# A projection in five column groups, the root of the norm applied at eviction, and the first rows turned raw as they land

**Trace summary.** One profiled execution on the slowest core, in us unless ns is written; L12 is line 12 of the kernel. 1 busy time (PEld: TensorE's weight loads), 2 busy tenths in 40 slices (PEclk: granted clock), 3 DMA queues, 4 the chain that ended last, 5 costly groups with the idle time before them and its releaser, 6 DMA issues.

```text
span 821.6 us, 12232 instructions
## 1 busy us (share of the span) xinstructions
PE 809.4 (99%) x4451; PEld 680.6 (83%) x4451; DVE 565.8 (69%) x827; ACT 427.6 (52%) x722; POOL 55.9 (7%) x97
## 2 busy tenths in 40 slices
PE   7999999999999999999999999999999999999996
PEld 7997767877898888888899877677778988888885
DVE  6667767867676766666767677688775676666773
ACT  6455765664354444433564476558544554433442
POOL 2430000000010000000013100000000100000000
PEclk9999999999999999999999999999999999999999
DMA  8976653554357555666556757345344575666541
GB/s 278 228 235 203 182 180 105 143 175 161 110 158 231 171 181 181 202 204 203 173 154 194 243 170 209 101 152 162 109 158 147 182 226 183 204 204 192 179 140 51
DMA packets 85658, 145.12 MB, mean 177 GB/s; under 512 B 5036, under 2 KB 54448, under 8 KB 85616
## 3 DMA queue, kind: packets, MB, share of 16 engines
q1 hardware_dynamic: 82912, 137.12, 52.0%
q0 software_dynamic: 2496, 7.36, 3.4%
q10 hardware_dynamic: 208, 0.08, 0.0%
HBM read 143.49 MB, written 1.05 MB: 176 GB/s over the span
## 4 chain that ended last, share of the span: by engine, by line
PE 94%; DVE 3%; ACT 1%; POOL 1%; DMA 0%; issue 0%; POOLq 0%; ACTq 0%
PE bank_w L1300 14%; PE bank_w L1302 13%; PE bank_w L1301 13%; PE bank_acc L1300 8%; PE bank_acc L1301 8%; PE bank_acc L1302 8%; PE bank_w L1595 5%; PE bank_ox L1595 5%; PE bank_w L1597 3%; PE bank_ox L1597 3%; PE bank_acc L1396 2%; PE bank_ox L1426 2%; PE bank_acc L1409 2%; DVE w_lo L876 2%; DMA cst<-in_table 0%; PE bank_ox L1302 0%
## 5 line engine op out<-in xcount | busy, mean ns | idle before, releaser
L876 DVE TENSOR_TENSOR w_lo<-raw,w_hi 128x1024 fp32r<-128x1024 f32 (+1 forms) x256 | 307.6, 1243 | 56.2 <-ACT w_hi L614 55.8
L614 ACT ACTIVATE w_hi<-raw 128x1024 fp32r<-128x1024 f32 (+1 forms) x256 | 259.5, 1061 | 35.7 <-DMA raw<-in_w_gate 11.9
L1300 PE MATMUL bank_w<-w_hi,act_both 128*128 128x268 f32 (+1 forms) x512 | 178.1, 348 | 0.7 <-DVE act_both L903 0.6
L1302 PE MATMUL bank_w<-w_hi,act_both 128*128 128x268 f32 (+1 forms) x512 | 173.9, 340 | 0.0
L1301 PE MATMUL bank_w<-w_lo,act_both 128*128 128x268 f32 (+1 forms) x512 | 173.7, 339 | 0.0
L1300 PEld LDWEIGHTS bank_w<-w_hi,act_both 128*128 128x128 f32 x512 | 96.2, 188 | 16.8 <-issue 6.0
L1302 PEld LDWEIGHTS bank_w<-w_hi,act_both 128*128 128x128 f32 x512 | 96.2, 188 | 11.1
L1301 PEld LDWEIGHTS bank_w<-w_lo,act_both 128*128 128x128 f32 x512 | 96.3, 188 | 10.2 <-issue 0.5
L1300 PE MATMUL bank_acc<-w_hi,part_hi 128*128 128x512 f32 x256 | 100.2, 391 | 0.0
L1301 PE MATMUL bank_acc<-w_lo,part_hi 128*128 128x512 f32 x256 | 100.1, 391 | 0.0
L1302 PE MATMUL bank_acc<-w_hi,part_lo 128*128 128x512 f32 x256 | 99.9, 390 | 0.0
(11 more groups left out here) (197 smaller groups left out, 1173.8 us busy)
## 6 DMA issues: line engine op xcount, KB each, us to landing
raw<-in_w_ff SPq DMA_DIRECT2D x128, 512.0 KB, 4.6
raw<-in_w_gate SPq DMA_DIRECT2D x64, 512.0 KB, 4.7
raw<-in_w_in SPq DMA_DIRECT2D x32, 536.0 KB, 5.5
raw<-in_w_o SPq DMA_DIRECT2D x16, 512.0 KB, 4.6
gate_row<-in_b_gate POOLq DMA_DIRECT2D x16, 256.0 KB, 4.4
raw<-in_w_branch SPq DMA_DIRECT2D x16, 256.0 KB, 4.5
raw<-in_w_branch SPq DMA_DIRECT2D x8, 512.0 KB, 4.5
xs<-in_x SPq DMA_DIRECT2D x2, 512.0 KB, 4.2
```

Of the source, the lines that this page charges most:

```text
L614: nc.scalar.activation(half_view(w_hi, c, h), raw_half(c, h), ACT.Copy).then_inc(w_hi_ready, 1)
L876: nc.vector.tensor_tensor(half_view(w_lo, c, hf), raw_half(c, hf), f32(half_view(w_hi, c, hf)), ALU.subtract).then_inc(w_lo_ready, 1)
L1300: nc.tensor.matmul(dst, s_hi, m_hi, start=first, stop=False)
L1302: ins = nc.tensor.matmul(dst, s_lo, m_hi, start=False, stop=last)
```

**Timings so far.**

| what | value |
|---|---|
| time, median of 3 runs | 823.09 us (822.76 to 823.43) |
| profiled execution | 823.43 us, span 821.6 us |
| granted TensorE clock | 0.998 |
| busy: TensorE, VectorE, ScalarE, GpSimd | 99%, 69%, 52%, 7% of the span |
| chain of waits that ended last | TensorE 94%, VectorE 3%, ScalarE 1%, GpSimd 1% |
| idle TensorE at the start, until the identity has landed | 4.7 us |
| idle TensorE ahead of the first projection pass | 0.6 us |
| idle TensorE at the second layer's first transposes | 0.4 us |
| high part of a weight half (ScalarE), mean | 1061 ns |
| remainder of a weight half (VectorE), mean | 1243 ns |
| norm gain rows, two loads of 8 KB, issue to landing | 4.5 us |
| x, two loads of 512 KB, issue to landing | 4.2 us |

**Computes.**

```python
def rms_norm(x, g):
    y = x * lax.rsqrt(jnp.mean(x * x, axis=-1, keepdims=True) + EPS)
    return y * g

for l in range(2):
    h = rms_norm(x, norm1_g[l])
    (aq, ak, av, bq, bk, bv, cq, ck, cv, c_q, c_kv, k_rope) = jnp.split(h @ w_in[l], cuts, axis=-1)   # 1024 x 2144
    ...
    g = jax.nn.sigmoid(h @ w_gate[l] + b_gate[l])          # 1024 x 4096
    x = x + jnp.sum(g * y, axis=2) @ w_o[l]
    h2 = rms_norm(x, norm2_g[l])
    x = x + jnp.square(jax.nn.relu(h2 @ w_ff1[l])) @ w_ff2[l]
return rms_norm(x, final_g)
```

**Change tried.**

- The projection runs over five groups of columns, 512, 384, 384, 512 and 352 wide in memory order; a group's weights are two chunks of four feature blocks each.
- The rows are transposed without the inverse root. It is multiplied in where the projection and the gates leave PSUM. The scaled copies go away.
- In the first layer x comes in four loads of 256 columns, alternating with the first four weight halves. Each part is transposed ahead of the passes of the part before it. The passes of the first group run part by part, for both token tiles, with those that need the split remainder of the weights last.
- TensorE multiplies zeros from a cleared tile until x has landed, where it waited for the identity. The gains of the first norm are turned alone, the other vectors after the first group.
- At the end of the first layer's MLP the residuals are turned raw between the last passes.
- The bias rows of the gates are loaded later, and all steps tied to a chunk number move by two.

```diff
-IN_N = 8
-IN_C = IN_W // IN_N
+IN_AT = [AQ, BQ, (BQ + CQ) // 2, CQ, DCQ, IN_W]
+IN_G = len(IN_AT) - 1
+IN_N = 2 * IN_G
...
-        def in_bank(j, t, l):
-
-            return j if l and j < 2 else t
-
...
+        def in_bank(g, t, l):
+
+            return (bank_w[:, t, :] if l or g else bank_acc[:, 2 + t, :])[:, 0:in_width(g)]
+
...
-            for t in range(T):
-                sp.dma_start(xs[:, t, :], x[0, t * P:(t + 1) * P, :]).then_inc(x_landed[t], 16)
+            def load_x(q):
+
+                cols = slice(q * 256, (q + 1) * 256)
+                src = x[0].rearrange("(t p) d -> p t d", p=P)
+                sp.dma_start(xs[:, :, cols], src[:, :, cols]).then_inc(x_landed[q], 16)
...
+            for q in range(4):
+                load_x(q)
+                load_half(q // 2, q % 2, 0)
...
+            def in_evac(g, l):
+
+                act.wait_ge(in_half, l * IN_G + (g + 1))
+                if g == 0:
+                    act.wait_ge(rstd_ready, 2 * l * T + 1)
+                nc.scalar.activation(qkv[:, 0, IN_AT[g]:IN_AT[g + 1]], in_bank(g, 0, l),
+                                     ACT.Copy, scale=rstd[:, 0:1]).then_inc(in_act, 1)
...
-            square_sum(0, 0)
-            square_sum(0, 1)
-            split_hi_half(0, 0, 0)
             act.wait_ge(vec_ready, 1)
-            turned_hi_both(0, G1, 0, range(0, KD // 2))
-            split_hi_half(0, 1, 0)
-            turned_hi_both(0, G1, 0, range(KD // 2, KD))
-            split_hi(1, 0)
-            in_evac(0, 0)
+            for kc in range(0, KD, 2):
+                turned_hi_first((kc, kc + 1))
+                split_hi_half(kc // 4, kc // 2 % 2, 0)
             split_hi(2, 0)
+            split_hi(3, 0)
+            for p in range(len(PIECES_OF_FIRST)):
+                square_sum(0, p)
             for l in range(DEPTH):
                 if l:
+                    turned_hi(2 * l, G1, l, 0, range(0, KD // 2))
                     square_sum(2 * l, 0)
+                    turned_hi(2 * l, G1, l, 0, range(KD // 2, KD))
                     square_sum(2 * l, 1)
-                    scale_right(2 * l, 0)
-                    turned_hi(2 * l, G1, l, 0, range(KD))
+                    turned_hi(2 * l, G1, l, 1, range(0, KD // 2))
                     square_sum(2 * l, 2)
+                    turned_hi(2 * l, G1, l, 1, range(KD // 2, KD))
                     square_sum(2 * l, 3)
-                    in_evac(0, l)
-                    scale_right(2 * l, 1)
-                    turned_hi(2 * l, G1, l, 1, range(KD))
                     split_hi(2, l)
...
-                nc.vector.tensor_tensor(gate_slot(g // 2, 2 * t + g % 2), bank_w[:, t, :], gate_row[:, g % 2, :],
-                                        ALU.add).then_inc(gate_read, 1)
+                nc.vector.scalar_tensor_tensor(out=gate_slot(g // 2, 2 * t + g % 2), in0=bank_w[:, t, :],
+                                               scalar=rstd[:, t:t + 1], in1=gate_row[:, g % 2, :], op0=ALU.mult,
+                                               op1=ALU.add).then_inc(gate_read, 1)
 
...
+            def gains(n, bank, a, b):
+
+                dve.wait_ge(rows_turned, n)
+                nc.vector.tensor_copy(vec_all[:, a:b], bank[:, a:b]).then_inc(vec_ready, 1)
+
+            gains(1, bank_acc[:, 2, :], 0, DEPTH * KD)
             dve.wait_ge(vec_ready, 1)
-            split_lo_half(0, 0, 0)
-            turned_lo_both(0, G1, 0, range(0, KD // 2))
-            split_lo_half(0, 1, 0)
-            turned_lo_both(0, G1, 0, range(KD // 2, KD))
-            split_lo(1, 0)
+            for kc in range(0, KD, 2):
+                turned_lo_first((kc, kc + 1))
...
+                    if 0 < s <= IN_N and s % 2 == 0:
+                        dve.wait_ge(w_used, used_count(l, s - 1))
+                        if s == 2:
+                            dve.wait_ge(rstd_ready, 2 * l * T + 2)
+                        nc.vector.tensor_scalar(qkv[:, 1, IN_AT[s // 2 - 1]:IN_AT[s // 2]], in_bank(s // 2 - 1, 1, l),
+                                                rstd[:, 1:2], None, ALU.mult).then_inc(in_dve, 1)
...
                     residual(k, 0, last)
+                    split_lo_half(1, 0, l + 1)
                     residual(k, 1, last)
-                    scale_left(k, 0)
+                    split_lo_half(1, 1, l + 1)
+                    turned_lo(k, G1, l + 1, 0, range(0, KD // 2))
                     residual(k, 2, last)
-                    turned_lo(k, G1, l + 1, 0, range(0, KD // 2))
+                    turned_lo(k, G1, l + 1, 0, range(KD // 2, KD))
                     residual(k, 3, last)
-                    turned_lo(k, G1, l + 1, 0, range(KD // 2, KD))
-                    scale_left(k, 1)
                     turned_lo(k, G1, l + 1, 1, range(KD))
                     split_lo(2, l + 1)
...
-                    nc.tensor.matmul(bank_w[:, 1, 0:P], ident, ident, start=True, stop=True)
+                    nc.tensor.matmul(bank_w[:, 1, 0:P], mix[:, 0, 0:P], mix[:, 0, 0:P], start=True, stop=True)
...
-            def turn_h(l, t):
-
-                pe.wait_ge(h_ready, l * T + (t + 1))
-                turn(h, t, 2 * l, range(0, KD // 2))
-                pe.wait_ge(h_right_ready, l * T + (t + 1))
-                turn(h, t, 2 * l, range(KD // 2, KD))
+            def turn_first(q):
+
+                pe.wait_ge(x_landed[q], 16)
+                for t in range(T):
+                    turn(xs, t, 0, (2 * q, 2 * q + 1))
...
             def project_first_layer():
 
-                left, right = range(0, KD // 2), range(KD // 2, KD)
-                for hf, kcs in enumerate((left, right)):
-                    pe.wait_ge(w_lo_ready, hf + 1 + 2 * RAW)
-                    project(0, 0, 0, kcs, [2 * (kc + 1) for kc in kcs])
-                    project(0, 1, 0, kcs)
-                pe.wait_ge(in_act, 1)
-                for hf, kcs in enumerate((left, right)):
-                    pe.wait_ge(w_lo_ready, 2 + hf + 1 + 2 * RAW)
-                    project(1, 0, 0, kcs)
-                pe.wait_ge(in_dve, 1)
-                project(1, 1, 0)
+                for kc in range(0, KD, 2):
+                    half, k = divmod(kc, KD // 2)
+                    hi, lo = k_view(w_hi, half, KD // 2, 0), k_view(w_lo, half, KD // 2, 0)
+                    if kc < KD - 2:
+                        turn_first(kc // 2 + 1)
+                    toks = [slice(t * P, (t + 1) * P) for t in range(T)]
+                    pairs = [(t, u) for t in range(T) for u in range(2)]
+                    pe.wait_ge(w_hi_ready, kc // 2 + 1)
+                    pe.wait_ge(h_hi_ready, 2 * (kc + 2))
+                    for t, u in pairs:
+                        nc.tensor.matmul(in_bank(0, t, 0), act_hi[:, kc + u, toks[t]], hi[:, k + u, :],
+                                         start=kc + u == 0, stop=False)
+                    pe.wait_ge(h_lo_ready, 2 * (kc + 2))
+                    for t, u in pairs:
+                        nc.tensor.matmul(in_bank(0, t, 0), act_lo[:, kc + u, toks[t]], hi[:, k + u, :],
+                                         start=False, stop=False)
+                    pe.wait_ge(w_lo_ready, kc // 2 + 1 + 2 * RAW)
+                    for t, u in pairs:
+                        ins = nc.tensor.matmul(in_bank(0, t, 0), act_hi[:, kc + u, toks[t]], lo[:, k + u, :],
+                                               start=False, stop=kc + u == KD - 1)
+                        if kc == KD - 2 and (t, u) == (0, 1):
+                            ins.then_inc(in_half, 1)
+                    if k:
+                        ins.then_inc(w_used, 1)
 
...
             def project_next_layer(l):
 
-                left, right = range(0, KD // 2), range(KD // 2, KD)
                 base = 2 * l * 2 * KD
+                counts = [base + kc + 1 for kc in range(2 * KD)]
                 pe.wait_ge(w_lo_ready, lo_count(l, 0))
-                project(0, 0, l, lo_counts=[base + kc + 1 for kc in range(KD)])
+                project_part(0, 0, l, 0, lo_counts=counts[0:4])
+                turn_x(2 * l, 2)
                 pe.wait_ge(w_lo_ready, lo_count(l, 1))
-                project(1, 0, l, left)
-                turn_h(l, 1)
-                project(1, 0, l, right)
-                pe.wait_ge(in_act, l * IN_N + 1)
-                project(0, 1, l, lo_counts=[base + KD + kc + 1 for kc in range(KD)])
-                pe.wait_ge(in_act, l * IN_N + 2)
-                project(1, 1, l)
-
...
-                pe.wait_ge(in_dve, l * IN_N + j)
-                project(j, 1, l)
+                project_part(0, 0, l, 1, (0, 1), counts[4:6])
+                turn_x(2 * l, 3)
+                project_part(0, 0, l, 1, (2, 3), counts[6:8])
+                project_part(0, 1, l, 0, lo_counts=counts[8:12])
+                project_part(0, 1, l, 1, lo_counts=counts[12:16])
+
+            def project(g, t, l):
+
+                if l or g > 1:
+                    pe.wait_ge((in_act, in_dve)[t], l * IN_G + g)
```

(121 more changed lines are left out.)

149 lines of the change are left out of this document (70 added, 79 removed), and 6 rows, old and new, of the table X_AT.

**After the run.** New time over old: 1.013, so slower.

The changed kernel takes 834.08 us (median of 4 runs, 832.14 to 834.85) against 822.97 us before (4 runs on the same chip, 822.76 to 823.43): a ratio of 1.013, 95% interval 1.0116 to 1.0144. It is slower by 11.1 us. The forecast was 819.3 us, in a range of 816.8 to 821.4.

A forecast was written before the change was run, and what follows sets the result against it. The prediction took TensorE, busy 99% of the span, to bound the kernel; start 1.7, passes 1.6 and boundary 0.5 summed to 3.8 us saved, giving 819.3 us, range 816.8 to 821.4.

The forecast's parts named there:

- That evictions and bias loads are off TensorE's path: Whole kernel: dropping the scaled copy, evicting with the root and moving bias loads mostly lie off TensorE's path; no size given.
- that TensorE sets the pace after the first quarter of x: First layer's start: a quarter's 12 passes take 2.8 us of TensorE against 1.9 on ScalarE and about 2.1 on VectorE.
- The start: Kernel start: first pass at about 8.4 us, 3.2 earlier; 12 transposes between passes give back 1.5; net 1.7 us saved.
- The passes: Projection in both layers: regrouped passes take 46.5 us a layer against 47.3, saving 0.8 a layer, 1.6 in all.
- The boundary: Between the layers: residuals turned raw remove the 0.38 us wait for scaled rows, perhaps 0.5 us with the refill.
- The other side as forecast: First layer's start: each of four quarters of x late by 1.5 us, costing 6, ending at 825; chance of slower 0.05.

**Why the prediction was wrong.**

The main cause of the 11.1 us is a new coupling in the projection, not its arithmetic. VectorE evicts a group's second token tile behind the split of a chunk three further on, and the chunks of that stretch land late while GpSimd's two loads of the relative bias are in flight. With the eviction put back ahead of the split and these loads (with the additions that wait for them) issued after those of the gates' bias, the kernel took 823.0 us, a ratio of 0.9997 to the kernel before (0.9988 to 1.0006), against 834.1. The groups, the four loads of x and the raw transposes all stayed in. The eviction's place is what the change altered; the loads stood in nearly the same place before (28.2 us now, 29.4 then) and did no harm there, so moving them removes the pressure and does not undo a step of the change. Alone, the eviction gave 3.4 us and the loads 2.7, with a spread of the runs of about 3; both gave 11.1. Each alone left a wait of 5.4 to 5.5 us in the first layer. With the loads moved, it was the old wait, now behind VectorE's norm and split; with the eviction moved, it came one group later, behind ScalarE's eviction, which waits for the eighth chunk.

- **That evictions and bias loads are off TensorE's path, and that TensorE sets the pace after the first quarter of x.** This step failed. The prediction compared the engines' work per quarter of x (2.8 us of TensorE, 1.9 of ScalarE, 2.1 of VectorE) and stopped there. It gave a price to what was removed, and none to the new order of VectorE's queue and to the landing of the chunks behind the first two. TensorE then stood 7.7 us in the first layer's projection and 2.8 in the second's.
- **The order on VectorE.** Before, each of VectorE's evictions stood ahead of the split of its step; the change placed it at the head of the next even step, behind the split. In the second layer this alone made the loss: with only the eviction moved, the second projection took 49.8 us instead of 53.1, as before the change (49.9). ScalarE's eviction comes late in the same way: with both moves made, it ended the last long wait, of 3.0 us, and began 6.5 us after its bank was done. It was left in its place in every run, so what its order costs is open.
- **The landings.** A load needs its raw buffer, which is free when VectorE has made the remainder two chunks earlier, and the second half of the seventh chunk was issued at 28.4 us, among GpSimd's loads, and landed 10.1 us later. The kernel before had a load as slow (10.2 us) in the same stretch without a wait of TensorE. There a chunk was worked for 5.9 us before the next was needed; now the second chunk of a group is needed a quarter of a group after the first. That this burst of demand is why the slow load now shows is argued, not tried by itself.
- **The start.** Forecast 3.2 us earlier for the first pass, and 1.7 net, with 1.5 given back to 12 transposes between the passes; measured 4.0 earlier (7.56 against 11.59 us), and about 3.3 at column 512. The mechanism was right and the size low: four transposes between passes cost 0.35 us and not 0.49 (they start at 10.43 us, the next pass at 10.78). But the lead was lost at once: the fourth chunk's second half was issued at 17.4 us, landed at 22.1, and TensorE stood 1.87 us for it. In no run was that wait under 1.2 us, except where products of the identity, which nobody reads, were put into it. A faster start moves a wait unless the loads behind it are also faster.
- **The passes.** Forecast 0.8 us a layer. A 384-column pass takes 0.174 us, as drawn on the line, and with both moves made the second projection takes 48.3 us against 49.9, 1.6 less. Its passes alone can account for 0.8 of that.
- **The boundary and the rest.** Forecast 0.5 us. The stretch from the first gate to the second projection is 1.8 us shorter, and the last one 1.1. The wait of 0.38 us for the scaled rows is gone, as forecast; the rest of the first gain, and what shortened the last stretch, were not traced.
- **The clock.** Not in the forecast at all. The waits brought three stretches of 3.4 us at 1.2 GHz, 5.1 us of work in all. With TensorE kept busy through the waits the kernel took 831.3 us with a mean clock of 0.999 and not 0.992: about 3 us of the loss went with the clock, with a spread of the runs as large.
- **The other side as forecast** (825 us, by every quarter of x coming late) named the wrong place: from the first pass at 7.56 us to the last of the four quarters TensorE stood in no wait above 0.2 us. The loss lay behind them.

Even with both moves the change gains nothing. It wins 4.5 us: 1.8 from the first gate to the second projection, 1.6 in that projection and 1.1 behind it. They pay for a first projection that reaches the gates 4.1 us later (64.2 against 60.1), with waits of 1.7 and 3.0 us and one stretch of half clock. With ScalarE's square sums of x moved into a gap as well, the gates began at 61.2 us, but the second projection took 50.8 us, and the time was still 823.0 us. Whether more raw buffers would turn that into a gain was not tried.

**What to carry to other kernels.**

When a change regroups work, write down for each engine the order of its queue around the new groups, and ask of every instruction that frees a bank or a buffer what it now stands behind; an eviction belongs ahead of a split whose load may be late. Ask also when the next load can be issued, and add its measured landing, the slow one (here 10 us, not the median of 4.5) where another queue is active. A critical chain names one tie of several: where two are of like length, undoing either may give little (about 3 us each here) and undoing both gives all (11.1).

**What the runs showed of the hardware.**

- Beside four additions on GpSimd (0.9 us each, one after the other) one subtraction on VectorE with two operands in SBUF took 5.3 us instead of 1.2. With the additions nine microseconds later it took 1.2 us again. The Trainium skill, in "SBUF — State Buffer", section "SBUF: two separate sides", says that VectorE and GpSimd share one pair of ports as an exclusive lock, for a VectorE operation with two SBUF inputs against a GpSimd operation that reads SBUF, and that the loser is fully blocked. The run agrees that VectorE is held. It says also that whoever starts first has the pair; here the record has the subtraction start first, at 46.6 us against 47.27, and it was held through all four additions, to end 1.1 us behind the last. Whether it had the ports before then, the record does not tell: GpSimd was issuing loads until the additions began. In the kernel before, the same pair of operations met otherwise: the subtraction, begun at 49.0 us during the first addition (from 48.6), took 2.0 us, and one of the four additions 1.95 us in its turn, which agrees with the rule.
- A weight half of 512 KB took 10.1 us from issue to landing with GpSimd's loads of the relative bias in flight. The halves for the gates and the MLP took 4.8 and 4.5 us (medians). With the bias loads moved away the four halves of that stretch took 7.1 us instead of 9.9, so these loads are a part of the slowness and not all of it.
- TensorE's granted clock fell to half after waits of 1.87, 5.13 and 2.59 us, at the first passes behind the wait and not in it, for 3.4 us each. After the wait of 5.4 us that was left when the eviction alone was moved, it was at half for 6.8 us. After waits of 1.69, 1.82 and 1.85 us at the same place in other runs it stayed full, so the length of the wait alone does not tell what follows.
